# Norms: both factors in one VectorE operation, shift added in ScalarE's copy, samples once a norm

## What was changed

VectorE multiplies x by the prompt's gain and by 1/rms in one operation, for the 1024 prompt columns alone. ScalarE adds the shift in the same operation that writes `hh`. `tmp` keeps the value without the shift, and VectorE adds the shift as it subtracts `hh` for `hl`. The sample columns of all 8 row tiles are made once a norm, in a tensor `smp` of their own, by three VectorE operations on 64 elements a partition, one ScalarE copy into `hh` and one VectorE subtraction into `hl`.

```diff
@@ ScalarE, modulated(n)
-                def part(k, lo, hi):
-                    x = tmp[:, k % 2, max(lo, NS):hi]
-                    link(act.activation(x, x, ACT.Identity, bias=modT[:, l, 24 * w + k, NS:NC], scale=gain[:, n, k, NS:NC]))
-                    if lo == 0:
-                        act.wait_ge(norm_affine, KT * n + k + 1)
-                    act.activation(hh[:, k, lo:hi], tmp[:, k % 2, lo:hi], ACT.Copy).then_inc(norm_hi, 1)
+                def shifted(k, lo, hi):
+                    return act.activation(hh[:, k, lo:hi], tmp[:, k % 2, lo:hi], ACT.Identity,
+                                          bias=modT[:, l, 24 * w + k, NS:NC])
 
                 for c in range(3):
                     act.wait_ge(norm_scaled, NT * n + c + 1)
-                    part(0, c * CH, (c + 1) * CH)
+                    last = shifted(0, max(c * CH, NS), (c + 1) * CH)
+                    if c == 0:
+                        act.wait_ge(norm_affine, n + 1)
+                        last = act.activation(hh[:, :, 0:NS], smp[:, :, :], ACT.Copy)
+                    last.then_inc(norm_hi, 1)
                 for k in range(1, KT):
                     act.wait_ge(norm_scaled, NT * n + k + 3)
-                    part(k, 0, T)
+                    shifted(k, NS, T).then_inc(norm_hi, 1)
@@ VectorE, norm(n)
+                def scaled(k, cols):
+                    stt(out=tmp[:, k % 2, cols], in0=xT[:, k, cols], scalar=gain[:, n, k, NS:NC], in1=rstd[:, cols],
+                        op0=ALU.mult, op1=ALU.mult).then_inc(norm_scaled, 1)
+
                 def lows(k, at, cols):
                     dve.wait_ge(norm_hi, at)
-                    tt(hl[:, k, cols], tmp[:, k % 2, cols], hh[:, k, cols].bitcast(F32), ALU.subtract).then_inc(h_ready, 1)
+                    stt(out=hl[:, k, cols], in0=tmp[:, k % 2, cols], scalar=modT[:, l, 24 * w + k, NS:NC],
+                        in1=hh[:, k, cols].bitcast(F32), op0=ALU.add, op1=ALU.subtract).then_inc(h_ready, 1)
 
                 def low(k):
                     if k:
-                        lows(k, NT * n + k + 3, slice(0, T))
+                        lows(k, NT * n + k + 3, slice(NS, T))
                     else:
+                        dve.wait_ge(norm_hi, NT * n + 1)
+                        tt(hl[:, :, 0:NS], smp[:, :, :], hh[:, :, 0:NS].bitcast(F32), ALU.subtract)
                         for c in range(3):
-                            lows(0, NT * n + c + 1, slice(c * CH, (c + 1) * CH))
-
-                def samples(k, at):
-                    dve.wait_ge(norm_scaled, at)
-                    link(tt(tmp[:, k % 2, 0:NS], tmp[:, k % 2, 0:NS], gain[:, n, k, 0:NS], ALU.mult))
-                    tt(tmp[:, k % 2, 0:NS], tmp[:, k % 2, 0:NS], modT[:, l, 24 * w + k, 0:NS], ALU.add
-                       ).then_inc(norm_affine, 1)
+                            lows(0, NT * n + c + 1, slice(max(c * CH, NS), (c + 1) * CH))
+
+                def samples():
+                    link(tt(smp[:, :, :], xT[:, :, 0:NS], rstd[:, 0:NS].unsqueeze(1).to_broadcast([P, KT, NS]), ALU.mult))
+                    link(tt(smp[:, :, :], smp[:, :, :], gain[:, n, :, 0:NS], ALU.mult))
+                    tt(smp[:, :, :], smp[:, :, :], modT[:, l, 24 * w:24 * w + KT, 0:NS], ALU.add).then_inc(norm_affine, 1)
 
                 for c in range(3):
-                    cols = slice(c * CH, (c + 1) * CH)
                     dve.wait_ge(rstd_ready, 3 * n + c + 1)
-                    tt(tmp[:, 0, cols], xT[:, 0, cols], rstd[:, cols], ALU.mult).then_inc(norm_scaled, 1)
+                    scaled(0, slice(max(c * CH, NS), (c + 1) * CH))
                     if c == 0:
-                        samples(0, NT * n + 1)
+                        samples()
                 for k in range(1, KT):
                     if k >= 2:
                         dve.wait_ge(h_ready, NT * n + k + 1)
-                    tt(tmp[:, k % 2, :], xT[:, k, :], rstd[:, :], ALU.mult).then_inc(norm_scaled, 1)
-                    samples(k, NT * n + k + 3)
-                    if k:
-                        low(k - 1)
+                    scaled(k, slice(NS, T))
+                    low(k - 1)
                 low(KT - 1)
```

More of the change, by code:

```diff
@@ L145, in build @@
         scT = put("scT", [P, KT, NC])
+        smp = put("smp", [P, KT, NS])
         lay = top[0]
```

## The program it belongs to

```python
def rms_norm(x, gain):
    xf = x.astype(jnp.float32)
    y = xf * lax.rsqrt(jnp.mean(xf * xf, axis=-1, keepdims=True) + EPS)
    return (y * gain.astype(jnp.float32)).astype(x.dtype)

def modulate(h, shift, scale):
    return h * (1 + scale) + shift

            h = modulate(rms_norm(x, g_mix[li]), sh_m, sc_m)
...
            x = x + gt_m * m
            h = modulate(rms_norm(x, g_ffn[li]), sh_f, sc_f)
            x = x + gt_f * sq_relu_mlp(h, w_ff1[li], w_ff2[li])
```

## Where the time went without the edit

| | before |
|---|---|
| time, median of 3 runs (range) | 2874.97 us (2873.2 to 2877.28) |
| span of the profiled execution | 2876.2 us |
| TensorE busy | 2768.0 us (96%) |
| VectorE busy | 1328.4 us (46%) |
| ScalarE busy | 551.7 us (19%) |
| GpSimd busy | 885.6 us (31%) |
| share of the chain that ended last: TensorE, VectorE, ScalarE | 90%, 5%, 2% |

### One profiled run, no edit

How to read it: one execution, slowest core, us unless ns; L and a number is a source line. 1 busy time by engine, 2 the same in 40 slices (tenths; PEclk the granted TensorE clock), 3 DMA queues, 4 the chain that set the end, 5 groups by cost and what they waited for, 6 DMA issues and landing times.

```text
span 2876.2 us, 42218 instructions
## 1 busy us (share of the span) xinstructions
PE 2768.0 (96%) x16931; PEld 2495.9 (87%) x16931; DVE 1328.4 (46%) x2130; ACT 551.7 (19%) x861; POOL 885.6 (31%) x490
## 2 busy tenths in 40 slices
PE   5999989999999999999998999999999999999998
PEld 3899955557899999999998999944999999999998
DVE  4215767773463434343437114166354443544445
ACT  4200014442231100100113123144140001010100
POOL 2322245553223232323232332200232324333330
PEclk9999989999999999999999999999999999999999
DMA  8311167776313223223112123141311111111111
GB/s 318 120 42 44 47 222 241 243 256 216 103 59 106 71 89 102 67 96 110 37 52 96 45 74 110 30 149 64 111 37 45 52 36 51 36 58 41 47 44 59
DMA packets 208122, 275.34 MB, mean 96 GB/s; under 512 B 10742, under 2 KB 152713, under 8 KB 201068
## 3 DMA queue, kind: packets, MB, share of 16 engines
q1 hardware_dynamic: 204812, 255.89, 27.2%
q10 hardware_dynamic: 3024, 16.88, 1.5%
q0 software_dynamic: 144, 0.52, 0.0%
HBM read 245.24 MB, written 28.04 MB: 95 GB/s over the span
## 4 chain that ended last, share of the span: by engine, by line
PE 90%; DVE 5%; ACT 2%; issue 1%; DMA 1%; SPq 0%; DVEq 0%; ACTq 0%
PE ps L863 69%; PE ps L881 4%; PE ps L849 2%; PE ps L1161 2%; PE ps L1005 1%; PE ps L1186 1%; DVE xT L1873 1%; PE ps L1094 1%; PE ps L1313 1%; PE ps L1121 1%; PE ps L1302 1%; PE ps L1146 1%; PE ps L1341 1%; PE ps L912 1%; PE ps L1320 1%
## 5 line engine op out<-in xcount | busy, mean ns | idle before, releaser
L764 POOL CAST whi<-stage 128x1024 fp32r<-128x1024 f32 x194 | 207.5, 1070 | 1762.6 <-PE ps L863 1297.9
L863 PE MATMUL ps<-hh,whi 128*128 128x344 f32 x2832 | 608.5, 323 | 6.2 <-issue 2.5
L863 PE MATMUL ps<-hl,whi 128*128 128x344 f32 x2832 | 602.2, 321 | 0.0
L863 PE MATMUL ps<-hh,wlo 128*128 128x344 f32 x2832 | 598.4, 320 | 0.0
L765 POOL TENSOR_TENSOR wlo<-stage,whi 128x1024 fp32r<-128x1024 f32 x194 | 519.4, 2677 | 15.5
L863 PEld LDWEIGHTS ps<-hh,whi 128*128 128x128 f32 x2832 | 475.1, 188 | 26.9 <-issue 25.2
L863 PEld LDWEIGHTS ps<-hl,whi 128*128 128x128 f32 x2832 | 480.2, 189 | 0.0
L863 PEld LDWEIGHTS ps<-hh,wlo 128*128 128x128 f32 x2832 | 472.5, 188 | 0.0
L863 PE MATMUL ps<-hid_hi,whi 128*128 128x344 f32 x1536 | 330.8, 323 | 10.7 <-DVE xT L1873 10.7
L1894 DVE TENSOR_TENSOR tmp<-tmp 128x1032 f32<-128x1032 f32 x64 | 81.4, 1271 | 532.3 <-ACT tmp L1504 532.3
L863 PE MATMUL ps<-hid_lo,whi 128*128 128x344 f32 x1536 | 326.2, 320 | 0.0
(11 more groups left out here) (342 smaller groups left out, 2539.6 us busy)
## 6 DMA issues: line engine op xcount, KB each, us to landing
stage<-in_w_ff_dram SPq DMA_DIRECT2D x128, 512.0 KB, 3.9
kpages<-in_cache_k_dram SPq DMA_DIRECT2D x128, 256.0 KB, 3.8
vpages<-in_cache_v_dram SPq DMA_DIRECT2D x128, 256.0 KB, 3.8
ada_late<-in_w_ada_dram SPq DMA_DIRECT2D x32, 1024.0 KB, 5.4
stage<-in_w_in_even_dram SPq DMA_DIRECT2D x25, 512.0 KB, 3.9
stage<-in_w_in_odd_dram SPq DMA_DIRECT2D x25, 512.0 KB, 3.9
xstore<-xT ACTq DMA_DIRECT2D x2, 4128.0 KB, 12.6
xT<-xstore SPq DMA_DIRECT2D x2, 4128.0 KB, 13.3
```

Of the source, the lines that this page charges most:

```text
L764: link(pool.tensor_copy(whi[:, u.c % 4, :], stage[:, u.c % 2, :]))
L863: last = pe.matmul(ps[:, 3 * t.par + c, 0:CH], w, x[:, c * CH:(c + 1) * CH], start=(k == 0 and q == 0), stop=(k == n - 1 and q == 2))
```

## Measured

The kernel needs nearly the same time, 0.17% less.

| | before | after |
|---|---|---|
| time, median of 16 runs each (range) | 2873.72 us (2870.83 to 2877.28) | 2868.14 us (2865.34 to 2875.12) |
| ratio, 95% interval | | 0.9983 (0.9976 to 0.9990) |
| span of the profiled execution | 2876.2 us | 2868.7 us |
| ScalarE busy | 551.7 us | 513.5 us |
| VectorE busy | 1328.4 us | 1323.3 us |

The kernel became faster by 0.17%, at least 0.10% and at most 0.24% by the interval. ScalarE lost 38 us of work, seven times what the kernel gained. The medians differ by 5.6 us; the ratio, which is not simply that of the two medians, says 4.9 us. Run again beside the experiments, the same kernel came out at a ratio of 0.9989 (0.9980 to 0.9997), about 3.2 us faster, while the medians differ by 1.8 us (2872.74 against 2874.56 us). The two intervals overlap from 0.9980 to 0.9990.

What follows compares the result with a forecast made beforehand. The prediction took TensorE to set the pace in the norms behind the start. Four starts of 0.25 us plus about 1.0 us of gaps made 2 us gained, to 2873.0 us, range 2870.0 to 2876.5.

Steps and rivals of the forecast that it cites:

- TensorE sets the pace behind the start: In the norms, after the first third TensorE hardly waits, about 3.1 us a row tile; work taken off ScalarE and VectorE buys nothing.
- VectorE's combined operations take 1285 ns: VectorE's two large passes on each row tile take 1285 ns each, 2.57 us a tile, still under TensorE's 3.1 us.
- The slower case of 0.4 us more for each: VectorE sets the norms' pace at 3.4 us a tile: about 10 us, to 2884 us; slower by over 0.2% given 0.03.
- The start comes 0.25 us earlier in each of four norms: Before each norm's first matmul, a 64-element sample copy replaces ScalarE's 0.49 us copy at half its time, 0.25 us sooner.
- The gaps between the thirds: Thirds follow every 0.7 us, not 1.1 us: TensorE's 0.42 us gap closes, 0.2 us in each other norm, about 1.0 us.
- the sum: Over the four norms, 4 x 0.25 us from the starts plus about 1.0 us of gaps: 2 us, 0.07% of the kernel.

## Looking back

### Why the prediction was half right

The prediction said 2873.0 us (2870.0 to 2876.5): 2 us gained, all at the starts of the norms, and nothing from the work taken off both engines. Measured were 2868.14 us, 5.6 us under before, outside the range. Before and after, a norm ends in two tensors that TensorE multiplies by weights, a high part that ScalarE writes and a low part that VectorE writes; the first of its eight row tiles is handed over in three thirds.

- **TensorE sets the pace behind the start, so the large saving is worth nothing.** Right for the saving. ScalarE lost 38 us of work, and with row tiles 1 to 7 changed alone the four norms shrank by 0.28 us of 149.41 us, less than the 0.56 us by which they differed between two traces of the same code. ScalarE's idle time ahead of its operations on these row tiles, waiting for VectorE, rose from 8.8 to 36.1 us. Not quite right for the pace: in norm 2 of one trace, with the clock at 1.00, TensorE waited 1.1 us in all for low parts from VectorE.
- **VectorE's combined operations take 1285 ns.** Right: 1284 and 1279 ns, 2.56 us a row tile. TensorE at full clock takes 11.36 us for 72 such matmuls, so 2.84 us for the 18 of a row tile. The slower case of 0.4 us more for each, which would have let VectorE set the pace, did not come. The plain operation took 1232 ns for 1032 columns. The page "VectorE: DVE Perf Modes" of the Trainium skill (section The TRN2 errata) gives (N+151)/0.96 ns for it, 1232 ns, and the trace agrees.
- **The start comes 0.25 us earlier in each of four norms.** Under-sized. It was 0.29 us in norm 0 and 0.46 to 0.47 us in the others, 1.69 us in all and not 1.0. The prediction priced only the copy that got shorter (0.49 to 0.24 us). It missed that the remaining operation has one operand less for each partition (0.65 to 0.56 us) and no longer has to be waited for by the next, so that the step to the next took 0.47 us and not 0.68 us. It also took the samples as ready: in norm 0 ScalarE's copy waited for VectorE's three operations on them and came after 0.59 us, and VectorE's own first operation on that path grew from 0.52 to 0.57 us.
- **The gaps between the thirds are worth about 1.0 us.** Under-sized: the norms shrank by 3.18 us, of which 1.69 us is the start and 1.49 us the gaps and the clock around them. Norm 2 alone gave 1.21 us of that 1.49 us, of its 1.68 us in all; it had two gaps, 0.42 and 0.48 us, and the sum had given it 0.2 us with no row read for it. (With the change the clock stayed at 1.00 in norm 2 in one trace, with waits of up to 0.43 us for the low parts; in the other it was at half from the first matmul on. The stretch was 32.89 and 33.00 us.) In norms 0 and 3, given 0.2 us each, there was nothing beyond the start (-0.03 and 0.02 us).
- **The time.** Right in direction, short in size. The step that failed is the sum, 2 us from the starts and the gaps, where the norms of two traces gave 3.18 and 3.12 us. By itself that error would have left the time inside the range.
- **The range.** Too narrow. The other 3.7 us between 2873.0 and 2868.14 us have two parts. The forecast started from the 2874.97 us of three runs, and the median of 16 was 2873.72 us, 1.25 us less. And 2.4 us of the 5.6 us did not come back: with the same kernel measured again, the ratio was 0.9989 (0.9980 to 0.9997), 3.2 us. A straight-line fit of the times to the kernel and the mean granted clock puts the first 16 runs of after 5.0 us (3.9 to 6.0) under before at equal clock, and the repeat 3.2 us (2.1 to 4.3). So the clock explains about 1 us of the 2.4 us and the rest stays open. One candidate is the first load of the kernel, which took 3.00 us in the profiled one of the first runs and 5.01 to 5.18 us in seven other traces, with the change and without it; but that is one execution. Of runs of one and the same kernel those with a mean granted clock of 0.986 took 2865.7 us and those with 0.982 took 2874.6 us. Four of the first 16 runs of after had 0.986, one of 35 runs of before did. The range left no room for that scatter. Whether the change itself makes the high clock more frequent is open; the repeated runs of it, 12, had none at 0.986.

The main cause of the measured gain is the first row tile of each norm: with it alone changed, the samples of all row tiles made once a norm, and ScalarE's two passes put back on the seven other row tiles, the kernel was 3.0 us faster at equal clock by that fit (1.8 to 4.2 us), against 3.2 us for the whole change, and the four norms took 146.56 us against 146.23 us with the whole change and 149.41 us before. In norm 1 ScalarE hands TensorE its first third 0.47 us sooner and then needs 1.04 us and not 2.27 us for the next two. What the second part is worth hangs on TensorE's clock: with it at 1.00 four matmuls are through a third in 0.64 us and wait for the next, with it at 0.50 they need 1.15 us and hide ScalarE's old 1.09 us a third.

### What to carry to other kernels

Work taken off engines that run beside the bound one is worth only what shortens the first hand-over and the hand-overs right behind it: read these few operations one by one, in every place where the code runs, as one of four norms here had twice the gaps of another. For two operations in a row on ScalarE count the step from start to start, not the lengths: the wait of the second for the first, and each operand of one value for each partition, is part of it. Ask, too, whether what the second reads is ready by then: in norm 0 the samples were not, and 0.12 us of the gain was lost to that. And where one kernel scatters by 9 us with its mean clock, a change of 3 us is better read from the stretches of two traces around it, which scattered by 0.6 us here, and from runs compared at equal clock, than from two medians, which gave 5.6 us once and 1.8 us once.

### What the runs showed that was not expected

Where TensorE's clock falls to half after its wait for a norm differs between executions of nearly the same code: at norm 1 it was at half from the first matmul on in the kernel before with only the new tensor placed and never used, and fell 1.3 us after it with the change on the first row tile and the samples alone (clock 1.00 over the first eight matmuls, 0.50 over the next ones). Windows of the latter, with length, busy time and matmuls of TensorE, its weight loads, VectorE, ScalarE, GpSimd, then the granted clock, the DMA share and GB/s:

```profile
786.60:788.00 1.40, 1.33 (x8) 1.36 (x9) 1.40 (x3) 1.18 (x3) 0.00 (x0) 1.00 0.00 0
788.10:791.30 3.20, 3.20 (x13) 3.20 (x12) 3.17 (x5) 2.66 (x3) 0.00 (x0) 0.50 0.00 0
```

The page "TensorE: Matmul & The Clock Gate" of the Trainium skill (section Part 1: The HAM clock gate) says that the clock is decided in windows that run freely and do not begin with the kernel, so that the point of change moves from run to run; that it moves, these traces show. Where the clock falls decides whether a gap shows: the same code, with ScalarE's two passes over the first row tile, waited 0.42 us for its second third in one trace and not at all in another.

The new tensor alone, added to the kernel before and never read or written, gave a median 2.4 us above before (ratio 1.0008, 1.0000 to 1.0017) with a mean clock of 0.9824 against 0.9833. At equal clock, by the fit, the difference is 0.5 us with an interval across zero. Whether a shift of 256 bytes can move the clock, or 11 runs are too few, stays open.
